# Index scores of a sparse-attention layer: the widest token tile's head sums moved from VectorE to GpSimd

### What is the reference?

```python
# SEQ = 512, IDX_HEADS = 8, IDX_DIM = 32, topk = 128, two layers
rel = jax.nn.relu(jnp.einsum('bqhd,bkd->bqhk', qib, k_idx))
score = jnp.einsum('bqh,bqhk->bqk', wb, rel).astype(jnp.float32)
score = jnp.where(causal[None], score, -jnp.inf)
_, sel = lax.top_k(score, topk)
```

### What does the change do?

The units are interleaved by head (tile 3, then 1, then 2) and the rectified buffers become four. The units of tile 3 go to GpSimd, which has no fused multiply-and-add here: it multiplies the rectified buffer in place by the weight column and then adds it to the score, waiting for its own result in between. It also adds the causal mask to the last 128 columns of tile 3. VectorE keeps tiles 1 and 2, and waits for GpSimd before the stage ends.

```diff
@@ -1703,10 +1703,19 @@
 
 
     nc = c.nc
-    units = [(t, h) for t in range(1, TT) for h in range(IDX_H)]
+    units = [(t, h) for h in range(IDX_H) for t in (3, 1, 2)]
+    on_pool = [t == 3 for t, h in units]
+    RELS = 4
     with ExitStack() as ctx:
-        rel = ctx.enter_context(nc.sbuf_tensor(name + "rel", [P, 3, SEQ], F32))
-        with c.stage(name, "dots", "rectified", "summed") as (block, dots, rectified, summed):
+        rel = ctx.enter_context(nc.sbuf_tensor(name + "rel", [P, RELS, SEQ], F32))
+        with c.stage(name, "dots", "rectified", "dve_summed", "pool_summed", "masked") as (
+                block, dots, rectified, dve_summed, pool_summed, masked):
+            def wait_summed(engine, u):
+                if on_pool[u]:
+                    engine.wait_ge(pool_summed, 2 * sum(on_pool[:u + 1]) - 1)
+                else:
+                    engine.wait_ge(dve_summed, u + 1 - sum(on_pool[:u + 1]))
+
             @block.tensor
             def _(pe):
                 for u, (t, h) in enumerate(units):
@@ -1722,30 +1731,57 @@
             def _(act):
                 for u, (t, h) in enumerate(units):
                     act.wait_ge(dots, u + 1)
-                    if u >= 3:
-                        act.wait_ge(summed, u - 2)
-                    nc.scalar.activation(rel[:, u % 3, 0:(t + 1) * P], c.ps[:, u % 8, 0:(t + 1) * P],
+                    if u >= RELS:
+                        wait_summed(act, u - RELS)
+                    nc.scalar.activation(rel[:, u % RELS, 0:(t + 1) * P], c.ps[:, u % 8, 0:(t + 1) * P],
                                          ACT.Relu).then_inc(rectified, 1)
+
+            @block.gpsimd
+            def _(pool):
+                done = 0
+                for u, (t, h) in enumerate(units):
+                    if not on_pool[u]:
+                        continue
+                    r, s = rel[:, u % RELS, :], score[:, t - 1, :]
+                    pool.wait_ge(rectified, u + 1)
+                    if h == 0:
+                        nc.gpsimd.tensor_scalar(s, r, weights[:, t, h:h + 1], None, ALU.mult).then_inc(pool_summed, 1)
+                    else:
+                        nc.gpsimd.tensor_scalar(r, r, weights[:, t, h:h + 1], None, ALU.mult).then_inc(pool_summed, 1)
+                        done += 1
+                        pool.wait_ge(pool_summed, done)
+                        nc.gpsimd.tensor_tensor(s, s, r, ALU.add).then_inc(pool_summed, 1)
+                    done += 1
+                pool.wait_ge(pool_summed, done)
+                d = score[:, TT - 2, (TT - 1) * P:SEQ]
+                nc.gpsimd.tensor_tensor(d, d, c.causal, ALU.add).then_inc(masked, 1)
 
             @block.vector
             def _(dve):
+                last = {}
+                done = 0
                 for u, (t, h) in enumerate(units):
+                    if on_pool[u]:
+                        continue
                     nk = (t + 1) * P
                     w = weights[:, t, h:h + 1]
                     dve.wait_ge(rectified, u + 1)
                     if h == 0:
-                        nc.vector.tensor_scalar(score[:, t - 1, 0:nk], rel[:, u % 3, 0:nk], w, None,
-                                                ALU.mult).then_inc(summed, 1)
+                        nc.vector.tensor_scalar(score[:, t - 1, 0:nk], rel[:, u % RELS, 0:nk], w, None,
+                                                ALU.mult).then_inc(dve_summed, 1)
                     else:
-                        dve.wait_ge(summed, u)
-                        nc.vector.scalar_tensor_tensor(out=score[:, t - 1, 0:nk], in0=rel[:, u % 3, 0:nk],
+                        dve.wait_ge(dve_summed, last[t])
+                        nc.vector.scalar_tensor_tensor(out=score[:, t - 1, 0:nk], in0=rel[:, u % RELS, 0:nk],
                                                        scalar=w, in1=score[:, t - 1, 0:nk],
-                                                       op0=ALU.mult, op1=ALU.add).then_inc(summed, 1)
-                dve.wait_ge(summed, len(units))
-                for t in range(1, TT):
+                                                       op0=ALU.mult, op1=ALU.add).then_inc(dve_summed, 1)
+                    done += 1
+                    last[t] = done
+                dve.wait_ge(dve_summed, done)
+                for t in (1, 2):
                     d = score[:, t - 1, t * P:(t + 1) * P]
-                    nc.vector.tensor_tensor(d, d, c.causal, ALU.add).then_inc(summed, 1)
-                dve.wait_ge(summed, len(units) + TT - 1)
+                    nc.vector.tensor_tensor(d, d, c.causal, ALU.add).then_inc(dve_summed, 1)
+                dve.wait_ge(dve_summed, done + 2)
+                dve.wait_ge(masked, 1)
 
 
 def top_k_mask(nc, dve, step, score, best):
```

### Where does the old version spend its time?

The page is one execution under the profiler, slowest core; times in us unless marked ns, Lnnn a source line. Parts: engine busy times, 40 slices in busy tenths (PEclk is TensorE's granted clock), DMA queues, the critical chain, the costliest instruction groups (busy, mean ns, idle before and its releaser), DMA issues. The chain is left out here.

```text
span 3815.6 us, 44884 instructions
## 1 busy us (share of the span) xinstructions
PE 3335.3 (87%) x16848; PEld 2784.0 (73%) x16848; DVE 1928.5 (51%) x3608; ACT 1326.1 (35%) x2801; POOL 482.5 (13%) x464
## 2 busy tenths in 40 slices
PE   8987999989879999569768899999768869899996
PEld 6866788878667887467467778887666558778885
DVE  3477434334774342337555456564337555456554
ACT  3354423243544231324322233234324422232324
POOL 0041000000410000110104501010010106301010
PEclk9987999999879999778788999999868889999998
DMA  4200222132012220310010022221300010122221
GB/s 155 83 1 34 88 95 93 45 121 80 1 41 81 100 99 34 126 48 8 6 62 1 12 83 100 96 92 45 126 33 1 18 50 1 37 78 102 100 89 50
DMA packets 37041, 240.05 MB, mean 63 GB/s; under 512 B 4432, under 2 KB 4944, under 8 KB 13136
## 3 DMA queue, kind: packets, MB, share of 16 engines
q1 hardware_dynamic: 36528, 236.01, 17.4%
q10 hardware_dynamic: 288, 1.05, 0.1%
HBM read 234.95 MB, written 2.10 MB: 62 GB/s over the span
## 5 line engine op out<-in xcount | busy, mean ns | idle before, releaser
L257 PE MATMUL ps<-b_hl,bff_whl 128*128 128x512 f32 x704 | 275.4, 391 | 2.8 <-DVE b_hl L612 2.8
L259 PE MATMUL ps<-b_hl,bff_whl 128*128 128x512 f32 x704 | 274.8, 390 | 0.0
L258 PE MATMUL ps<-b_hl,bff_whl 128*128 128x512 f32 x704 | 274.8, 390 | 0.0
L240 DVE SCALAR_TENSOR_TENSOR bff_whl<-ring,b_cols,bff_whl 128x512 fp32r<-128x512 f32 (+1 forms) x224 | 153.2, 745 | 202.2 <-ACT bff_whl L227 202.0
L237 DVE TENSOR_TENSOR aff_whl<-ring,aff_whl 128x512 fp32r<-128x512 f32 x160 | 99.9, 687 | 224.0 <-ACT aff_whl L225 223.9
L257 PE MATMUL ps<-a_hl,aff_whl 128*128 128x512 f32 x512 | 201.4, 393 | 2.8 <-DVE a_hl L612 2.8
L257 PE MATMUL ps<-aff_whl,a_u 128*128 128x512 f32 x512 | 202.0, 395 | 0.0
L259 PE MATMUL ps<-aff_whl,a_u 128*128 128x512 f32 x512 | 202.0, 395 | 0.0
L258 PE MATMUL ps<-aff_whl,a_u 128*128 128x512 f32 x512 | 202.0, 395 | 0.0
L258 PE MATMUL ps<-a_hl,aff_whl 128*128 128x512 f32 x512 | 200.9, 392 | 0.0
L259 PE MATMUL ps<-a_hl,aff_whl 128*128 128x512 f32 x512 | 200.7, 392 | 0.0
(11 more groups left out here) (494 smaller groups left out, 8188.9 us busy)
## 6 DMA issues: line engine op xcount, KB each, us to landing
ring<-in_a_w_ff SPq DMA_DIRECT2D x64, 1024.0 KB, 4.6
ring<-in_b_w_up SPq DMA_DIRECT2D x32, 1024.0 KB, 4.7
ring<-in_a_w_in SPq DMA_DIRECT2D x20, 1024.0 KB, 6.0
ring<-in_b_w_down SPq DMA_DIRECT2D x16, 1024.0 KB, 4.6
ring<-in_b_w_in_att SPq DMA_DIRECT2D x12, 1024.0 KB, 7.6
ring<-in_b_w_up SPq DMA_DIRECT2D x16, 768.0 KB, 4.0
ring<-in_a_w_out SPq DMA_DIRECT2D x8, 1024.0 KB, 4.7
ring<-in_b_w_in_conv SPq DMA_DIRECT2D x8, 1024.0 KB, 4.8
```

Of the source, the lines that this page charges most:

```text
L240: self.c.nc.vector.scalar_tensor_tensor(out=self.part(j, 1, k), in0=src[:, k, :], scalar=g[:, row + k:row + k + 1], in1=self.part(j, 0, k) ...
L257: nc.tensor.matmul(bank, sh, mh, start=start, stop=False)
L258: nc.tensor.matmul(bank, sh, ml, start=False, stop=False)
L259: return nc.tensor.matmul(bank, sl, mh, start=False, stop=stop)
```

### How fast was the old version?

| what | value |
|---|---|
| time, median of 3 runs | 3809.08 us (3808.78 to 3814.98) |
| the profiled execution's own time | 3817.34 us |
| its span in the profile | 3815.6 us |
| busy share of the span: TensorE, VectorE, ScalarE, GpSimd | 87%, 51%, 35%, 13% |
| rectified buffer writes by ScalarE in both layers | 48, median 491 ns, first at 249.6 us |
| VectorE's runs of instructions on the 256-wide tile, first layer | 0.35 + 4.02 us |
| VectorE's runs of instructions on the 384-wide tile, first layer | 0.41 + 4.95 us |
| GpSimd addition or product, 128x128 | 0.46 us |
| GpSimd, from the start of an instruction at 283.60 us that takes 1.04 us to its dependent one | 1.11 us |
| VectorE 128x768 product with two SBUF operands, GpSimd in a memory fill | 0.95 us |

### What was expected?

GpSimd's chain was to bound the indexer stage: about 16.9 us alone plus some 6 us of contention with VectorE, ending 6 us later, 12 us in two layers. Predicted 3820 us, range 3810 to 3829.

### What happened to the run time?

About level: a run takes 0.34% more time than it did.

The changed kernel takes 3823.19 us, median of 6 runs (3821.86 to 3829.09), against 3810.03 us for the kernel before, median of 6 runs (3808.78 to 3814.98). The ratio is 1.0034, with a 95% interval from 1.0021 to 1.0047: slower by 13.2 us.

The account below looks back on a forecast made before the run.

Parts of the forecast that it names:

- two of its terms: Indexer stage, widest tile on GpSimd: about 16.9 us of GpSimd's work alone, and some 6 us added by contention with VectorE.
- That GpSimd's chain would set the end: Indexer stage, each layer: selection waits for both engines; slowed GpSimd makes the stage end near 273.3 instead of 267.3 us.
- GpSimd's work alone, 16.9 us: Widest tile in the indexer stage: products, additions, mask and waits on GpSimd undisturbed, hardly less than VectorE needed before.
- The additions: GpSimd's seven 128x512 additions in the indexer stage, at 1.27 us each, 8.9 us in all.
- the mask: GpSimd's one causal mask addition on the widest tile in the indexer stage, 0.46 us.
- the waits on its own results: GpSimd's 15 waits in the indexer stage for its own preceding instructions, about 1.1 us.
- the product by a column: GpSimd's eight weight products in the indexer stage: about 0.8 us each, scaled from a 128x128 copy, 6.4 us for eight.
- the upper bound: GpSimd's products in the indexer stage: at worst each costs as much as an addition, 10.1 us for eight.
- Six microseconds of contention per layer: Indexer stage: GpSimd loses about 0.65 us per microsecond of VectorE's work; 9.7 us of it adds some 6 us.
- The sum: Indexer stage: GpSimd's work alone plus contention ends it 6 us later per layer, 12 us in two layers.
- The strongest way to the other side: Indexer stage: fused sums disturb GpSimd far less, product 0.6 us; chain ends about 1.5 us earlier per layer, kernel 3806 us.

### Why was the prediction right in its outcome, though two of its terms missed?

The forecast was 3820 us, between 3810 and 3829 and slower by 0.3%; measured were 3823.19 us, slower by 0.34% (interval 0.21 to 0.47%). The direction, the stage and the size held. Two of the terms inside it did not, and by luck they cancelled.

**The main cause.** The stage lasts as long as its slowest engine's chain, and that is now GpSimd's: 22.6 us without a break, in a stage of 25.0 us that took 19.0 us before, in each of two layers. It has two instructions per head where VectorE had one, 1.56 us for the product and 1.26 us for the addition, where VectorE's fused sum took 0.75 us. With the seven later products left out the kernel took 3809.02 us and the stage 18.8 us; with all tiles on VectorE in the new order and with the new buffers it took 3807.91 us, and the stages 17.6 and 15.7 us. So the cost is in the work that GpSimd was given, above all in the products, and neither in the order nor in the buffers, which by themselves save 1.4 us in one layer and 3.3 us in the other. Whether GpSimd could do a head in one instruction was not tried.

**That GpSimd's chain would set the end: right.** Both engines must be done before the selection starts, and nothing later gave the time back: the two stages grew by 12.2 us together, the kernel by 13.2.

**GpSimd's work alone, 16.9 us: wrong, it was 22 us.** The additions (8.9 us for seven) and the mask (0.45 us) were right to within 0.1 us; the waits on its own results cost some 0.5 us where 1.1 was counted. The step that failed is the product by a column, estimated at 0.8 us by scaling a copy, with the addition's 1.27 us as the upper bound. It measured 1.56 us, so eight cost 12.5 us and not 6.4; even the bound was too low. That this is its own cost was shown with 20 rectified buffers instead of four: there VectorE finished 8.8 us before the stage's end, and after that the product still took 1.56 us. The same product with the column given as a repeated tensor took 1.03 us where VectorE's sums began only 0.55 us into it. The Trainium skill, GPSIMD Engine Reference, section 4.1, puts GpSimd at about half of VectorE's speed for operations on two inputs and roughly at line rate on one input. The additions here come near the first part (1.26 us, against 0.75 us for VectorE's sum of the same width, which also multiplies); the product by a column, at 1.56 us for 512 elements, is slower than the addition of two tensors, and VectorE took 0.48 us for a product of the same form, so here the measurement decides.

**Six microseconds of contention per layer: wrong, it was at most 0.3 us.** The forecast took from the rotary embeddings that GpSimd loses 0.65 us for each microsecond of VectorE's two-operand work. In the changed kernel only the first product (1.78 against 1.56 us) and the last addition (1.34 against 1.26 us) in the first layer, and two additions in the second (1.45 and 1.35 us), were longer than undisturbed ones. VectorE's sums took 0.488 and 0.613 us there, as before (0.484 and 0.618). The reason is the order in time: with four buffers ScalarE can write only after GpSimd's addition frees one, so the two sums of a head ran from 0.5 us into the product to its end, and this pairing disturbed neither. With 20 buffers the sums ran beside the additions too, and the engines did get in each other's way: VectorE's sums rose to 0.719 and 0.939 us, GpSimd's products by 0.2 to 0.3 us. With the two-operand product VectorE's 7.7 us of sums took 18.6 us while GpSimd lost 0.06 us on an addition and 0.32 us on a product. So the mechanism is real, but VectorE paid for most of it. With the column products it had the time to spare; with the two-operand product it had not, and ended the stage itself, 0.35 us after GpSimd. The Trainium skill, SBUF — State Buffer, section "Who interferes with whom", says that a VectorE instruction with two SBUF inputs contends with a GpSimd instruction that reads SBUF, and that the order of issue decides which one is held up. That the two contend agrees with the run of 20 buffers and with that of the two-operand product (0.719 and 0.939 us against 0.488 and 0.613; 18.6 us for 7.7 us of sums). In the changed kernel such sums beside the column product were not held up at all, and there the measurement decides. That the order of issue decides was not tested by itself.

**The sum.** 6.1 us too little for the products and about 5.7 us too much for contention, with 0.6 us too much for the waits, left the end of the stage where it was forecast: the last score was ready 24.43 us after the stage's first matrix product, against 18.45 us before, so 6.0 us later as forecast. Had only the products been corrected, the forecast would have been near 3832 us; had only the contention been, near 3809 us. Both lie outside the stated range.

**The strongest way to the other side**, that the fused sums hardly disturb GpSimd and that a product costs 0.6 us, came true in its first half. Its second half failed, and with it the gain.

### What carries over to other kernels?

Moving a share of work to a second engine helps only if that engine's chain for the share is shorter than what the first one needed for all of it; count its instructions, and price each by a row of the same form, scalar operands included, since a neighbouring form is neither an estimate nor a bound (1.56, 1.26 and 1.03 us here for three ways to work on 512 columns). When a rate of contention is borrowed from another stage, ask which engine pays it and whether the two will meet at all: buffer releases decide that. And before moving work, look at the order: interleaving independent sums and one more buffer alone took 4.7 us out of the two stages, most of it in the one where TensorE's granted clock was 0.82. After that the next limit has to be named as well: with GpSimd's products gone it was in part TensorE's pace, which the forecast of that run had left out.

### What did the runs show of the hardware that was not expected?

- GpSimd's product of 128x512 by a column of 128x1 takes 1.56 us (14 of them between 1.552 and 1.571 us), its addition of two 128x512 tensors 1.26 us, and its product by the same column as a repeated operand 1.03 us with VectorE's sums beginning 0.55 us into it.
- With both engines working on two SBUF operands all the time, VectorE was held to about one instruction for each of GpSimd's: 14 sums that need 0.49 to 0.61 us each took 18.6 us beside GpSimd instructions of 1.32 to 1.35 us.
- VectorE's sums that began 0.5 us after GpSimd's product by a column cost neither engine anything, while a product beside which sums ran through its start took 1.86 us. What in the product makes the difference was not tried.
- The same 48 matrix products ran at different granted clocks: means of 0.65 and 0.67 in the two 19.0 us stages, 0.54 in the two of 25 us, and, with all tiles on VectorE, 0.56 in the stage of 17.6 us and 0.82 in that of 15.7 us. So the length of the stage does not order them, and what does was not tried. At 0.53 to 0.56 TensorE supplied a head's products every 1.87 us, which held up ScalarE when the buffers no longer did.
